# Per-layer products and gate halves moved into late expert pairs, a shorter routing chain, and loads behind the first gather

**Profiler page.** The page is one execution under the profiler, slowest core; times in us unless marked ns, Lnnn a source line. Parts: engine busy times, 40 slices in busy tenths (PEclk is TensorE's granted clock), DMA queues, the critical chain, the costliest instruction groups (busy, mean ns, idle before and its releaser), DMA issues.

```text
span 977.4 us, 13114 instructions
## 1 busy us (share of the span) xinstructions
PE 898.3 (92%) x4571; PEld 616.4 (63%) x4571; DVE 477.0 (49%) x1162; ACT 359.0 (37%) x840; POOL 203.1 (21%) x305
## 2 busy tenths in 40 slices
PE   8999999999999899999879999989997777778998
PEld 8987878787887666645556778863332222223786
DVE  3573473737465589838787646541111112115552
ACT  4533443424243488843346523201111112114321
POOL 1241320404040144485600010010111011100100
PEclk9999999999999999999999999899999999999999
DMA  7434242332221511101412277889999999993511
GB/s 214 141 113 136 65 135 84 116 87 64 86 66 44 186 36 32 31 2 66 162 33 75 51 248 290 289 313 371 418 417 419 418 418 417 417 416 161 194 47 51
DMA packets 80086, 179.10 MB, mean 183 GB/s; under 512 B 16850, under 2 KB 32260, under 8 KB 80020
## 3 DMA queue, kind: packets, MB, share of 16 engines
q1 hardware_dynamic: 71556, 160.27, 45.3%
q0 software_dynamic: 7424, 17.98, 5.0%
q10 hardware_dynamic: 1040, 0.00, 0.1%
HBM read 163.92 MB, written 21.64 MB: 190 GB/s over the span
## 4 chain that ended last, share of the span: by engine, by line
PE 35%; DMA 15%; DVE 4%; issue 1%; ACT 1%; SPq 0%; DVEq 0%; ACTq 0%; POOLq 0%
DMA raw_e<-in_w_ei 12%; PE acc L677 6%; PE acc L805 5%; PE acc L1400 4%; PE acc L1437 4%; PE acc L693 3%; PE acc L1550 2%; PE tp L1383 2%; DMA raw_e<-in_w_eo 2%; PE acc L775 1%; PE acc L1511 1%; PE acc L1613 1%; PE tp L1534 1%; PE tp L666 1%; DMA xg<-hn_rows,src_row 1%
## 5 line engine op out<-in xcount | busy, mean ns | idle before, releaser
L1400 PE MATMUL acc<-whi,lhi 128*128 128x512 f32 (+2 forms) x432 | 168.8, 391 | 3.6 <-DVE wlo L1872 3.5
L1400 PE MATMUL acc<-whi,llo 128*128 128x512 f32 (+2 forms) x432 | 165.8, 384 | 0.0
L1400 PE MATMUL acc<-wlo,lhi 128*128 128x512 f32 (+2 forms) x432 | 165.8, 384 | 0.0
L677 PE MATMUL acc<-raw_e,xT 128*64 128x512 f32 x500 | 119.0, 605 | 29.3 <-DMA raw_e<-in_w_ei 27.8
L677 PEld LDWEIGHTS acc<-raw_e,xT 128*64 128x64 f32 x500 | 36.5, 138 | 107.5 <-issue 105.6
L1656 ACT ACTIVATE whi<-raw,gcol 128x512 fp32r<-128x512 f32 (+2 forms) x96 | 61.7, 690 | 114.8 <-issue 113.1
L1400 PEld LDWEIGHTS acc<-whi,lhi 128*128 128x128 f32 x432 | 81.3, 188 | 21.7 <-DVE wlo L1872 5.8
L1400 PEld LDWEIGHTS acc<-whi,llo 128*128 128x128 f32 x432 | 81.2, 188 | 16.7
L1400 PEld LDWEIGHTS acc<-wlo,lhi 128*128 128x128 f32 x432 | 81.4, 188 | 15.5
L1872 DVE SCALAR_TENSOR_TENSOR wlo<-raw,gcol,whi 128x512 fp32r<-128x512 f32 (+2 forms) x96 | 64.8, 717 | 47.3 <-ACT whi L1656 47.2
L1083 DVE TENSOR_TENSOR gg<-acc,gg 128x256 f32<-128x256 f32 x16 | 6.8, 425 | 133.8 <-ACT gg L828 133.8
(11 more groups left out here) (269 smaller groups left out, 1510.6 us busy)
## 6 DMA issues: line engine op xcount, KB each, us to landing
raw_e<-in_w_ei SPq DMA_DIRECT2D x125, 512.0 KB, 16.0
raw_e<-in_w_eo SPq DMA_DIRECT2D x64, 512.0 KB, 16.4
raw<-in_w_in SPq DMA_DIRECT2D x40, 512.0 KB, 3.5
raw<-in_w_out SPq DMA_DIRECT2D x8, 512.0 KB, 5.9
wp_raw<-in_w_ple_gate SPq DMA_DIRECT2D x8, 512.0 KB, 12.7
raw_e<-y_rows SPq DMA_DIRECT2D x4, 1024.0 KB, 8.6
va_rows<-raw POOLq DMA_DIRECT2D x12, 256.0 KB, 3.1
vh<-va_rows SPq DMA_DIRECT2D x8, 384.0 KB, 3.5
```

The lines of the kernel that those rows point to most:

```text
L677: mm = pe.matmul(acc[rows, 0, :], xT[:, 2 * c + k, rows], tile_in(slots[2 * c + b])[:, 512 * k:512 * k + 512], start=(c == 0 and k == 0), ...
L1400: mm = pe.matmul(bank, x, W[w], start=(kk == 0 and x is hi and w == 0), stop=(kk == c.kt - 1 and x is lo))
```

**Starting point.**

- median of 3 runs: 979.54 us
- the profiled execution's own time: 979.22 us
- its span: 977.4 us
- PE busy: 898.3 us (92%)
- DVE busy: 477.0 us (49%)
- ACT busy: 359.0 us (37%)
- HBM, mean over the span: 190 GB/s

**Task.**

```python
h = x + merged @ w['w_out']                       # 512 + 64 tokens, D_MODEL 1024
hn = _rms(h, w['g_ffn']).reshape(b * s, D_MODEL)
h = h + _hier_moe(hn, ...)                        # 32 experts, each token goes to 2 of one group
h = h + jax.nn.sigmoid(_rms(h, w['g_ple']) @ w['w_ple_gate']) * (pe @ w['w_ple_proj'])

def _hier_moe(x, ...):
    e_id = g_sel * EXP_PER_GROUP + i_top          # top group, then the top two experts in it
    ...
    for e in range(N_EXPERTS):
        a, b = jnp.split(x @ w_ei[e], 2, axis=-1) # w_ei[e] is 1024 x 512
        y = y + gate[:, e:e + 1] * ((jax.nn.silu(a) * b) @ w_eo[e])   # w_eo[e] is 256 x 1024
```

**Modification.** The products for token tile t are computed in pair 9 + t and copied to places 0 to 4 of `raw_e`. The gate halves are made in pairs 12 to 15. For this `LAST_FILL` says from which tile on a place is no longer refilled. `src_row` is written before gates and destinations, and alone releases the first gather; most late loads wait for that gather and for the rest of the plan. The filler matmuls (`keep_busy`) get new counts.

```diff
+    ROUTE_FILL = 2
-    PROJ_SPLIT = 10
+    PROJ_SPLIT, PROJ_FROM, TAIL_FILL = 7, 9, 36
+    LAST_FILL = {**{t: 100 for t in range(TILES)}, **{17 + k: 144 + 24 * (k // 4) for k in range(8)}}
+    GATE_SPLIT = {FIXED - 4: range(0, 2), FIXED - 3: range(2, 4)}
...
+        for m, n in enumerate(taken):
+            if m < SLOTS_E + EXTRA:
+                place[n], guest_of[n] = m, None
+            else:
+                while m >= LAST_FILL.get(place[taken[freed[0]]], PAIRS * EG):
+                    freed.pop(0)
+                guest_of[n] = freed.pop(0)
+                place[n] = place[taken[guest_of[n]]]
...
 def late_sync(sp):
...
+            for k in range(3, 5):
+                gate_weights(k)
             store_rows(TILES - 1)
-            for k in range(3, 7):
+            sp.wait_ge(routed, 2)
+            sp.wait_ge(ld_xg[0], 16)
+            fixed_tile(sp, PRELOADED - 1)
+            for t in range(TILES):
+                sp.dma_start(ptok(t)[0:ROWS[t], :], a["p"][t * P:t * P + ROWS[t], :]).then_inc(ld_p, 16)
+            for k in (5, 6, 7, 0, 1, 2):
                 gate_weights(k)
-            gate_weights(7)
-            sp.wait_ge(logits_done, TILES)
-            for k in range(2):
-                gate_weights(k)
-            sp.wait_ge(hn_sent, 16 * TILES)
-            gate_weights(2)
             sp.dma_start(wj_raw[:, :, :], a["w_ple_proj"].rearrange("(k p) n -> p k n", p=P)).then_inc(ld_wj, 16)
...
-            sp.wait_ge(routed, 1)
-            fixed_tile(sp, PRELOADED - 1)
-            for t in range(TILES):
-                sp.dma_start(ptok(t)[0:ROWS[t], :], a["p"][t * P:t * P + ROWS[t], :]).then_inc(ld_p, 16)
...
 def late_tensor(pe, turn, keep_busy):
...
-            keep_busy(18, 1)
+            keep_busy(13, 1)
...
-                mm = pe.matmul(acc[:, 0, 0:3 * PAIRS], R["in_block"][:, n, :], R["what"][:, n, :], start=(n == 0),
+                mm = pe.matmul(acc[:, 0, 0:PAIRS], R["in_block"][:, n, :], R["what"][:, n, 0:PAIRS], start=(n == 0),
                                stop=(n == 2 * TILES - 1))
             mm.then_inc(plan_done, 1)
-            keep_busy(16, 1)
-            pe.wait_ge(routed, 1)
+            pe.wait_ge(plan_in, 3)
+            for n in range(2 * TILES):
+                mm = pe.matmul(acc[:, 2, 0:2 * PAIRS], R["in_block"][:, n, :], R["what"][:, n, PAIRS:3 * PAIRS],
+                               start=(n == 0), stop=(n == 2 * TILES - 1))
+            mm.then_inc(plan_done, 1)
+            keep_busy(ROUTE_FILL, 1)
+            pe.wait_ge(routed, 2)
...
+                if PROJ_FROM <= i < PROJ_FROM + TILES:
+                    project(i)
...
-            for t in range(TILES):
-                for half in range(2):
...
-                    mm.then_inc(pj_done, 1)
...
-            keep_busy(5, 3)
+            keep_busy(TAIL_FILL, 3)
             turn_h(0)
             keep_busy(3, 3)
...
 def late_vector(dve, link):
...
+            link(dve.tensor_tensor_scan(R["startof"], R["step"], cnt[:, 0:NE], float(NE), ALU.add, ALU.add))
+            link(dve.scalar_tensor_tensor(R["later"], ranks[:, 0:TILES, :], float(SLOTS),
+                                          R["startof"].unsqueeze(1).broadcast_to([P, TILES, NE]), ALU.is_ge, ALU.mult))
...
+            dve.wait_ge(plan_done, 1)
+            dve.tensor_scalar(src_row[:, 0:PAIRS], acc[:, 0, 0:PAIRS], EMPTY, None, ALU.add).then_inc(routed, 1)
...
+            dve.wait_ge(plan_done, 2)
+            link(dve.tensor_scalar(dst_row[:, 0:PAIRS], acc[:, 2, 0:PAIRS], EMPTY, None, ALU.add))
+            link(dve.tensor_copy(gate_of[:, 0:PAIRS], acc[:, 2, PAIRS:2 * PAIRS]))
             dve.sem_inc(routed, 1)
...
-            for t in range(TILES):
-                dve.wait_ge(pj_done, 2 * t + 2)
-                dve.tensor_copy(pj(t)[0:ROWS[t], 512:D], acc[0:ROWS[t], 4 * (t % 2) + 1, :]).then_inc(pj_dve, 1)
...
 def late_gpsimd(pool, link, inverse_rms):
...
             gather(0)
+            pool.wait_ge(ld_xg[0], 16)
+            pool.wait_ge(routed, 2)
             gather(1)
```

More of the change, by code:

```diff
@@ L202, in trunk @@
         routing = ExitStack()
-        rt = sb("rt", [P, 3584], c=routing)
+        rt = sb("rt", [P, 3840], c=routing)
         routing.close()
@@ L295, in trunk @@
         square_junk = rt[:, 2560:3584]
+        slot_at = mask[:, 0:P]
         ysum = raw_e[:, SPARE:SPARE + 8, :].rearrange("p (b j) n -> p b j n", b=4)
@@ L306, in pj, with pj_bank @@
         def pj(t):
-            return raw_e[:, t, :] if t < PT else xT[:, :, :].rearrange("p k r -> p (k r)")
+            return raw_e[:, t, :]
+        def pj_bank(t):
+            return 2 + 2 * ((PROJ_FROM + t + 1) % 2)
         def part(at, n):
@@ L519, in trunk @@
             sem("h_turned"), sem("h_hi"), sem("h_lo"), sem("gate_done"), sem("gate_act"), sem("h_final"), sem("st_y"))
+        a14, a15 = EG * (FIXED - 2), EG * (FIXED - 1)
+        taken = [*range(a14), *range(a14, a14 + 8), *range(a15, a15 + 8), *range(a14 + 8, a15), *range(a15 + 8, a15 + EG)]
+        place, guest_of, landings = {}, {}, {}
+        freed = []
+        for m, n in enumerate(taken):
[6 more added lines that the diff above has]
+                place[n] = place[taken[guest_of[n]]]
+            landings[n] = 16 * (sum(place[k] == place[n] for k in taken[:m]) + 1)
+            if place[n] < SLOTS_E:
+                freed.append(m)
         def slot_of(n):
-            return n if n < SLOTS_E + EXTRA else (n - EXTRA) % SLOTS_E
+            return place[n]
         def landed(n):
-            return 16 if n < SLOTS_E + EXTRA else 16 * ((n - EXTRA) // SLOTS_E + 1)
+            return landings[n]
         def tile_in(slot):
@@ L554, in fixed_tile @@
         def fixed_tile(sp, n):
-            if n >= SLOTS_E + EXTRA:
-                sp.wait_ge(used_e, chunk_used(n - SLOTS_E - (EXTRA if n < 2 * SLOTS_E + EXTRA else 0)))
+            if guest_of[n] is not None:
+                sp.wait_ge(used_e, guest_of[n] // 2 + 1)
             expert_tile(sp, 2 * (n // EG) + n % 2, n % EG, slot_of(n), ld_e[slot_of(n)])
@@ L599, in late_sync @@
                          allow_slow_non_contiguous=True).then_inc(ld_wp, 16)
-            sp.wait_ge(routed, 1)
-            fixed_tile(sp, PRELOADED - 1)
-            for t in range(TILES):
-                sp.dma_start(ptok(t)[0:ROWS[t], :], a["p"][t * P:t * P + ROWS[t], :]).then_inc(ld_p, 16)
-            a14, a15 = EG * (FIXED - 2), EG * (FIXED - 1)
-            last_tiles = [*range(a14, a14 + 8), *range(a15, a15 + 8), *range(a14 + 8, a15), *range(a15 + 8, a15 + EG)]
-            for n in [*range(PRELOADED, a14), *last_tiles]:
+            for n in taken[PRELOADED:]:
                 fixed_tile(sp, n)
@@ L712, in finish_pair, with project @@
                     pe.wait_ge(yd_e, i - 1)
+                if PROJ_FROM < i <= PROJ_FROM + TILES:
+                    pe.wait_ge(pj_act, i - PROJ_FROM)
+                    pe.wait_ge(pj_dve, i - PROJ_FROM)
                 outputs(slots_of(i), i % 2, weights_of(i))
+            def project(i):
+                t = i - PROJ_FROM
+                if not t:
+                    pe.wait_ge(lo_j, 2)
+                pe.wait_ge(ya_e, i)
+                pe.wait_ge(yd_e, i)
+                for half in range(2):
+                    for k in range(2):
+                        for x, w in ((0, 0), (0, 1), (1, 0)):
+                            mm = pe.matmul(acc[0:ROWS[t], pj_bank(t) + half, :], p_half(x, t)[:, k, :],
+                                           (wj_hi, wj_lo)[w][:, k, 512 * half:512 * half + 512],
+                                           start=(k + x + w == 0), stop=(k == 1 and x == 1))
+                    mm.then_inc(pj_done, 1)
             pe.wait_ge(ld_xg[0], 16)
@@ L763, in late_tensor @@
             more_pairs(pe, n, pair)
-            pe.wait_ge(lo_j, 2)
             pe.wait_ge(ya_e, FIXED)
             pe.wait_ge(yd_e, FIXED)
-            for t in range(TILES):
-                for half in range(2):
[L771 to L777, removed]
-                    mm.then_inc(pj_done, 1)
             def turn_h(u):
@@ L816, in late_scalar @@
             act.activation(R["e2"], R["d2"], ACT.Exp).then_inc(exp2_out, 1)
-            act.wait_ge(routed, 1)
+            act.wait_ge(routed, 2)
             def tokens(i):
@@ L859, in late_scalar @@
                 turned_hidden(i)
+                if PROJ_FROM <= i < PROJ_FROM + TILES:
+                    t = i - PROJ_FROM
+                    act.wait_ge(pj_done, 2 * t + 1)
+                    act.activation(pj(t)[0:ROWS[t], 0:512], acc[0:ROWS[t], pj_bank(t), :], ACT.Copy).then_inc(pj_act, 1)
                 if i >= 2:
@@ L862, in late_scalar @@
                 result(i, i % 2, gate_of[:, i:i + 1], output_used(i))
+                gate_halves(GATE_SPLIT.get(i, ()))
                 if i == PROJ_SPLIT:
@@ L870, in late_scalar @@
             turned_hidden(i)
-            gate_halves(range(0, 3))
+            gate_halves(range(4, 6))
```

(84 more changed lines are left out.)

22 lines of the change are left out of this document (2 added, 20 removed).

**Predicted.** The prediction took the stream of expert weights, with DMA engines full at 418 GB/s, to bound the kernel. It summed 979.5 + 1 - 0.4 to about 980.0 us, range 975.5 to 984.5.

**After the run.** The kernel needs nearly the same time, 0.46% more.

The changed kernel takes 982.69 us (median of 11 runs, 979.09 to 985.90); the kernel before, timed beside it, takes 978.50 us (11 runs, 974.74 to 981.74). The ratio is 1.0046 with a 95% interval of 1.0028 to 1.0063: slower, by 2.7 to 6.2 us; the medians differ by 4.2 us. The time lies inside the forecast range (975.5 to 984.5), 2.7 us above the forecast 980.0. "Within 0.3%" was given the largest chance, and the kernel came out slower by more than that.

A forecast was written before the change was run, and what follows sets the result against it.

The forecast's parts named there:

- Within 0.3%: Whole kernel: the changed time stays within 0.3% of the time before, chance 0.52; faster had 0.26, slower 0.22.
- The stream's bytes set the end: Expert weight stream, about 662 to 890 us: DMA engines full at 418 GB/s, last tile lands when all bytes are moved.
- an earlier first pair helps only if it fills a DMA hole: First pair: starting near 647 instead of 654 us helps only if the DMA runs where it idled.
- The old hole of 6 us: From 654 to 662 us the DMA moves about 0.8 MB where 3.3 MB would fit; the change fills this.
- a new one of 8 to 9 us: About 638 to 648 us: a DMA hole opens as 5.3 MB of loads wait behind the first gather.
- the stream ends 0 to 2 us later: End of the expert weight stream: 0 to 2 us later than before, entered as 1 us in the sum.
- The gather alone: First gather: 6.66 us beside the gate loads, estimated to take about 3 us without them.
- The shorter VectorE chain: Routing, chain from 633.93 us: about 3.5 us of small VectorE steps taken out.
- The filler of 36 takes the place of the 14.16 us of products: Behind the last pair: 36 fillers take 16.7 us, TensorE ready near 914.9 against 914.99 us; gain some 0.4 us.
- too few places starve the stream: Late pairs: with 20, 16, then 12 places, 1 to 2 us lost in each of four, 986 us; slower had chance 0.22.
- the stream's term: Later end of the expert weight stream, added to the sum as 1 us.
- the gain at the end: Behind the last pair: some 0.4 us gained, from the second half of the rows being ready.

**Why the forecast of the time held, and which of its terms were off.**

The main cause: the change keeps the DMA engines idle longer around the first gather, in a kernel whose end is set by the bytes they move. Six blocks of gate weights and the product weights (4.2 MB) were loaded while the routing ran; after the change their loads wait until the rest of the plan is ready and the first gather has landed. In 52 us around the rank matmuls the DMA engines lost 13.6 us against the stream's 418 GB/s instead of 10.1, and in the last 60 us ahead of the last expert tile 4.2 instead of 3.4: 4.3 us more in all. The last expert tile came 262.1 us after the rank matmuls instead of 257.9, 4.2 us later. Behind that tile 1.0 us is gained (87.2 to 86.1 us): net 3.2 us from the marks, inside the measured 2.7 to 6.2. With routing, loads and the fillers there alone changed the kernel takes 983.56 us against 978.30 before; with products, gate halves and places alone 977.48, no different from before; with five of the six blocks put back ahead of the gather the changed kernel takes 975.92 instead of 982.69 and its last tile comes after 257.5 us, with TensorE's granted clock as low behind the rank matmuls (0.50).

Point by point, each step of the forecast first in a few words:

1. *The stream's bytes set the end; an earlier first pair helps only if it fills a DMA hole.* Right. The change starts the first pair 5.6 us earlier (16.10 instead of 21.66 us after the rank matmuls) and the last tile comes later. The strongest test: with the products moved, a filler of 26 and the old routing the kernel takes 971.85 us, with the new routing and the same loads ahead of the gather 972.75, the same within the noise, although its first pair is turned 2 us sooner.

2. *The old hole of 6 us is filled, a new one of 8 to 9 us opens; the stream ends 0 to 2 us later, 1 in the sum.* Right in kind, too small. The step that failed is the size of the new hole: 12 us, not 8 to 9. At 172, 2 and 82 GB/s the three stretches from 638 to 650 us lose 9.6 us, and the next two, at 257 and 324 GB/s, lose 2.4 us more, which had not been counted at all. Even by the forecast's own numbers, 8 to 9 us opened and 6 filled, the stream would have ended 2 to 3 us later and not 1. The gather alone was estimated at 3 us; it landed 4.2 us after its issue at 645.24 us, and the next load went out at 649.49 us. The loads also wait for the rest of the plan, which the forecast left out: here it was ready 0.6 us before the landing, and with routing and loads alone changed only 4.9 us after the gather's issue. Of such a DMA, issued from GpSimd, the Trainium skill, "DMA: Bandwidth & Descriptors", section "Anatomy of one DMA", says that beside the time for the bytes it has a fixed part of about 2 us, most of it the confirmation that the last byte has landed. The trace shows more here: the bytes (72 rows of 4 KB on average, 1,152 assignments over 16 pairs; 0.3 MB) would take some 0.7 us at 418 GB/s, by estimate, so that 3.5 of the 4.2 us are not the bytes.

3. *The shorter VectorE chain saves about 3.5 us.* Right: the gather is issued 11.39 instead of 14.86 us after the rank matmuls, 3.5 us. It bought nothing at the end, by point 1.

4. *The filler of 36 takes the place of the 14.16 us of products: 0.4 us gained.* Right in kind: 1.0 us gained. The filler ran 15.78 us and the turn waited for it 3 us after the sums were there. With 26 fillers the changed kernel takes 979.49 us and 83.4 instead of 86.1 us behind the last tile; with 5 it takes 983.92 us and 85.3 behind it, as the granted clock falls to 0.50 while TensorE idles.

5. *Slower still if too few places starve the stream, 986 us.* It starves, but costs about 0.7 us: in the 60 us ahead of the last tile the DMA engines fall short by 4.2 us instead of 3.4, since the kernel before loses nearly as much (3.2 us) in its last 5 us, as its queue runs out. Refilling the places longer left the time at 981.60 us, within noise.

That the time fell into the range was in part luck. The sum started from 979.5 us, the median of three runs; eleven runs put the kernel before at 978.50, so the base held 1.0 us that the change did not cost. As a change the sum said 0.6 us slower, and 4.2 were measured: the stream's term was 1 and came to 4.2, the gain at the end 0.4 and came to 1.0. Both signs were right; the chances leaned too far to "no change".

What stays open: part of the difference of the medians. In the profile after, the rank matmuls start 1.5 us later than before, at the end of work that is all but the same in both kernels; over the profiles of all kernels this mark lies anywhere from 629.0 to 637.4 us. In five profiles, from 629.0 to 629.9 us, the granted clock over the 8 us ahead of it is 1.00; in the seven later ones it is 0.5 to 0.6 for part of that time. What moves it further among those seven stays open. Nor was it tested why the kernel with the old routing and a filler of 26 did so well; its profile, as the only one, shows the granted clock at 1.0 throughout.

**What to carry to other kernels.**

When a stream of loads sets the end, look at an earlier start of the consumer only through the holes of the DMA: put loads that are due anyway into the time in which the routing computes, and never behind a wait that the stream itself does not need. Five blocks moved by a few lines were worth 6.8 us, a 5.6 us earlier first pair nothing that shows. Work that is taken off a path pays only when the filler put in its place ends with the wait it covers: 36 fillers cost some 3 us too much, 5 let the clock fall, and 26 fitted in four of five profiles; in the fifth the rows came 0.5 us later and the clock fell.

**What the runs showed of the hardware that was not expected.**

TensorE's granted clock can fall without a long pause. In all nine kernels with the shorter routing it is 0.50 to 0.59 from 12 to 16 us after the start of the rank matmuls, in the three with the old routing 1.00. In the changed kernel TensorE stood idle there for only 0.45 and 1.15 us ahead of the fall, and the clock is 0.50 to 0.65 for 12 us. With the old routing and filler 26 it stays at 1.00 over the same stretch, although TensorE stood idle for 1.88 us there:

```profile
644.00:648.00 4.00, 4.00 (x21) 3.51 (x20) 0.00 (x0) 0.00 (x0) 2.18 (x2) 1.00 1.04 399
648.00:652.00 4.00, 2.12 (x13) 1.67 (x12) 0.00 (x0) 0.10 (x1) 0.00 (x0) 1.00 1.06 367
652.00:656.00 4.00, 3.17 (x17) 1.35 (x17) 0.69 (x1) 1.78 (x2) 0.98 (x1) 1.00 0.57 176
```

Pauses of this length thus do not settle it. The shorter routing has fewer fillers (13 and 2 instead of 18 and 16) and its plan's matmuls come as two narrower groups; which of these lowers the clock was not tested. What it costs: the first pair's first product takes 9.12 us in the changed kernel and 8.76 in the kernel before, where the clock was 0.75 to 0.82, against 7.09 at 1.00 with the old routing and filler 26.

The Trainium skill, "TensorE: Matmul & The Clock Gate", section "What's actually happening", says that the clock falls to 1.2 GHz when TensorE has idled, returns to 2.4 GHz once it is busy again, and that the moment varies from run to run. The runs agree where TensorE idles for long: with the filler of 5 the clock is 0.50 behind an idle stretch of 10 us, and back at 1.00 from 918 us with TensorE at work again since 913. That the moment varies is seen ahead of the rank matmuls, where the work is all but the same and the clock is 1.00 in five profiles and 0.5 to 0.6 in seven. For the fall after pauses of 0.45 and 1.15 us no run shows whether this is what the page means.
